# An expert's slots dealt over 128 partitions in another order: sixteen runs of four, then the other sixteen

## The chip, the cores and the metric

One core of one Trainium2 chip runs the whole block. The metric is device time in microseconds of that core, as the median of several executions. The kernel before takes 1084.87 us, the median of 3 runs (1083.3 to 1086.03).

## What is computed

One layer of a streaming encoder over 512 frames of width 1024: a projection, a gated branch and an attention branch, their merge, a norm, a mixture of experts, a per-layer embedding and a last norm. What matters here is the mixture: 64 experts, each token takes 8 of them, and each expert computes on the tokens that chose it.

```python
def moe_ffn(x, ...):                                   # 512 tokens, D = 1024, 64 experts
    _, eidx = lax.top_k(jnp.where(emask, sel, -jnp.inf), TOP_K)      # 8 experts for each token
    ...
    def expert_block(args):
        tok, e = args
        xb = x_pad[tok]                                # rows gathered
        hb = jax.nn.silu(xb @ w_gate[e]) * (xb @ w_up[e])
        return hb @ w_down[e]                          # rows added back into their tokens
```

## The kernel before, in words

Every engine has its own program; semaphores tie them together. A first part (up to about 400 us) does the projection, both branches, the norm and the routing. A last part (from about 1005 us) does the embedding and the last norm. Between them one loop goes over the 64 experts, one step for each.

**An expert's slots.** Each expert has 128 places (`CAP`), one for each partition. Its tokens, in order, are its slots 0, 1, 2 and so on, as many as chose it; the routing gives 40 to 94 tokens to an expert, 64 in the mean. Which partition takes which slot is a table, `slots`, made once on POOL at the start (lines 197 to 201). `one_hot` (line 1818) compares a token's slot with the table, a small matmul (`locate`, line 1575) turns that into a list with a token number for each partition, and partitions whose slot is not taken get a number past the end. Two lists follow, `get_idx` and `put_idx`.

**A step.** In the step of expert x the queues do this. SP issues the gate and up weights of expert x+2 and the down weights of expert x, 1 MB each (`load_half`, line 505; `load_down`, line 1529), each after VectorE has freed the buffer (four buffers for gate and up, two for down). POOL scatters expert x-3 and gathers expert x+3 (`scatter`, line 1975; `gather`, line 1963). Both are indirect DMAs with one 4 KB row for each partition; a partition whose number is past the end moves no row. The scatter adds into one of two DRAM tensors, for even and odd experts. ScalarE makes the high parts of the weights (line 1702 for gate and up, 1711 for down), VectorE the low parts (1854 and 1859), TensorE turns the gathered rows (1591), multiplies gate and up of expert x in two halves, turns h, and multiplies down of expert x-2, three matmuls for each product (467 to 469).

**The table before.** Column c is partition c. It is written as `(r h u g v)` with h = c div 64, u = (c div 32) mod 2, g = (c div 4) mod 8, v = c mod 4, so that a run is four neighbouring partitions, and there are 32 runs. The value is 8h + 16u + g + 32v. Slots 0 to 7 so go to the first partition of runs 0 to 7, slots 8 to 15 to runs 16 to 23 (partitions from 64 on), slots 16 to 23 to runs 8 to 15 (from 32 on), slots 24 to 31 to runs 24 to 31, and then the same again with the next partition of each run.

Of the kernel before, what the change touches and what calls it, by code (L numbers as in the profile page):

```python
# [172 lines left out]
def set_constants(nc, m, pool, base_set, constants_set, cap):  # L173

    nc.gpsimd.memset(m.ones_bf[:], 1.0).then_inc(base_set, 1)
    nc.gpsimd.memset(m.one_row[:], 1.0).then_inc(base_set, 1)
    nc.gpsimd.memset(m.ident[:], 0.0).then_inc(base_set, 1)
    nc.gpsimd.memset(m.ident_bf[:], 0.0).then_inc(base_set, 1)
    nc.gpsimd.memset(m.future_bf[:], 0.0).then_inc(base_set, 1)
    nc.gpsimd.memset(m.earlier_bf[:], 1.0).then_inc(base_set, 1)  # L180
    nc.gpsimd.memset(m.lower_grp[:], 1.0).then_inc(base_set, 1)
    nc.gpsimd.memset(m.eps[:], LN_EPS).then_inc(base_set, 1)
    nc.gpsimd.memset(m.far[:], FAR).then_inc(base_set, 1)
    pool.wait_ge(base_set, 9)
    for eye in (m.ident, m.ident_bf):
        nc.gpsimd.affine_select(out=eye[:], in_=eye[:], compare_op=ALU.not_equal, fill=1.0, base=0,
                                pattern=[[-1, P]], channel_multiplier=1)

    nc.gpsimd.affine_select(out=m.future_bf[:], in_=m.future_bf[:], compare_op=ALU.is_gt, fill=-1e30,
                            base=0, pattern=[[-1, P]], channel_multiplier=1)  # L190

    nc.gpsimd.affine_select(out=m.earlier_bf[:], in_=m.earlier_bf[:], compare_op=ALU.is_gt, fill=0.0,
                            base=0, pattern=[[1, P]], channel_multiplier=-1)

    nc.gpsimd.affine_select(out=m.lower_grp[:], in_=m.lower_grp[:], compare_op=ALU.is_gt, fill=0.0,
                            base=0, pattern=[[1, NGRP], [-1, NGRP]], channel_multiplier=0).then_inc(constants_set, 1)
    rounds = -(-SEQ // cap)
    parts = m.slots[:, 0:rounds * cap].rearrange("p (r h u g v) -> p r h u g v", r=rounds, h=2, u=2, g=8)
    for u in range(2):
        nc.gpsimd.iota(parts[:, :, :, u], pattern=[[cap, rounds], [8, 2], [1, 8], [32, 4]], base=16 * u,  # L200
                       channel_multiplier=0, allow_small_or_imprecise_dtypes=True)


def deviation(nc, m, t):
# [335 lines left out]
def mix_stage(nc, m, ps, stack, norm_semaphores, a, h0, ring, merged_parts, CAP):  # L540
# [78 lines left out]
    def gpsimd(pool):  # L619
        set_constants(nc, m, pool, base_set, constants_set, CAP)  # L620

        def keep_past(block, fill):
            return nc.gpsimd.affine_select(out=block, in_=block, compare_op=ALU.is_gt, fill=fill, base=0,
                                           pattern=[[-1, P]], channel_multiplier=1)

        for s in range(NT * HEADS):
            n = width(s)
            pool.wait_ge(neg_ready, s + 1)
            keep_past(m.sig_neg[:, s % 2, n - P:n], 1.0).then_inc(neg_masked, 1)
            pool.wait_ge(sig_ready, s + 1)  # L630
            keep_past(m.sig_pos[s % 4][:, n - P:n], 0.0).then_inc(pos_masked, 1)
# [1684 lines left out]
```

## Time and profile before

| | |
|---|---|
| median of 3 runs | 1084.87 us (1083.3 to 1086.03) |
| the profiled execution | 1083.55 us, its span 1081.8 us |
| TensorE busy | 1061.8 us, 98% |
| VectorE busy | 857.5 us, 79% |
| ScalarE busy | 720.4 us, 67% |
| GpSimd busy | 277.9 us, 26% |
| DMA | 294.55 MB, 272 GB/s in the mean |
| the loop over experts | from about 400 us to 1005 us |

A row of the page or of an answer names the line, the engine and the operation with its tiles. "Idle before" is the time in which that engine stood still just ahead of the instruction, and the name behind the arrow is what ended it. The engines called POOL, ACT, DVE, PE and SPq are GpSimd, ScalarE, VectorE, TensorE and the DMA queue of SyncE; PEld is TensorE's weight load.

### The profile page before, as it was taken

Reading aid. Unit: us, or ns where it says so; the run is one execution under the profiler, and the core shown is the slowest. Engines: PE = TensorE matmul, PEld = TensorE weight load, DVE = VectorE, ACT = ScalarE, POOL = GpSimd, SP = SyncE. Lnnn points to the kernel's source line nnn. Section 1 sums busy time; section 2 is a strip of 40 time slices with the busy share of each in tenths; the row PEclk is TensorE's granted clock in tenths of the full one; section 3 lists DMA queues with packets and bytes.
Section 4 is the critical chain, followed back from the end, with each engine's and each line's share of the span. In section 5 each row is a group of like instructions: output and inputs, shape, how many; then the busy total and the mean of one; then the engine's idle time right before and its main releaser. Section 6 shows DMA issues by size and latency. Waiting matters only on the chain.

```text
span 1081.8 us, 15896 instructions
## 1 busy us (share of the span) xinstructions
PE 1061.8 (98%) x5354; PEld 863.4 (80%) x5354; DVE 857.5 (79%) x903; ACT 720.4 (67%) x826; POOL 277.9 (26%) x238
## 2 busy tenths in 40 slices
PE   8999999999999999999999999999999999999996
PEld 5888877778878767888888888888888888888685
DVE  6834356662455779999999999999999999999476
ACT  3621235452233446898888899888889888888743
POOL 1000034420003221333333333333333333432101
PEclk9999999999999999999999999999999999999998
DMA  8442222113351869999999999999999999999821
GB/s 294 154 156 78 78 78 78 41 50 145 116 205 59 330 204 326 383 386 386 386 382 390 392 372 388 389 393 388 384 385 377 386 382 395 375 389 338 279 111 61
DMA packets 72062, 294.55 MB, mean 272 GB/s; under 512 B 14801, under 2 KB 17873, under 8 KB 47186
## 3 DMA queue, kind: packets, MB, share of 16 engines
q1 hardware_dynamic: 52432, 256.16, 60.2%
q0 software_dynamic: 19008, 35.71, 12.8%
q10 hardware_dynamic: 578, 2.10, 0.5%
q8 instruction: 26, 0.43, 0.2%
q14 instruction: 18, 0.15, 0.0%
HBM read 283.41 MB, written 44.04 MB: 303 GB/s over the span
## 4 chain that ended last, share of the span: by engine, by line
PE 94%; DVE 3%; ACT 1%; issue 1%; DMA 0%; DVEq 0%; SPq 0%; ACTq 0%
PE ps L467 27%; PE ps L469 26%; PE ps L468 26%; PE ps L1591 5%; PE ps L1615 1%; PE ps L1304 1%; PE ps L797 1%; PE ps L818 1%; PE ps L805 1%; ACT w_hi L428 1%; PE ps L357 1%; PE ps L2112 1%; DVE w_lo L451 1%; DMA ln_g<-in_ln_in_g 0%; DVE x_rows L344 0%
## 5 line engine op out<-in xcount | busy, mean ns | idle before, releaser
L1854 DVE TENSOR_TENSOR w_lo<-gu_raw,w_hi 128x2048 fp32r<-128x2048 f32 x128 | 292.4, 2285 | 4.8 <-ACT w_hi L1702 4.7
L1702 ACT ACTIVATE w_hi<-gu_raw 128x2048 fp32r<-128x2048 f32 x128 | 244.9, 1915 | 3.5 <-DMA gu_raw<-in_moe_w_up 3.5
L467 PE MATMUL ps<-w_hi,xgT_hi 128*128 128x512 f32 x512 | 200.4, 391 | 0.8 <-issue 0.8
L469 PE MATMUL ps<-w_hi,xgT_lo 128*128 128x512 f32 x512 | 199.8, 390 | 0.0
L468 PE MATMUL ps<-w_lo,xgT_hi 128*128 128x512 f32 x512 | 199.3, 389 | 0.0
L1859 DVE TENSOR_TENSOR dn_lo<-dn_raw,dn_hi 128x2048 fp32r<-128x2048 f32 x62 | 142.1, 2292 | 19.0 <-ACT dn_hi L1711 18.2
L1711 ACT ACTIVATE dn_hi<-dn_raw 128x2048 fp32r<-128x2048 f32 x62 | 118.8, 1916 | 0.0
L1963 POOL DMA_INDIRECT xg<-h_rows,get_idx x64 | 70.1, 1095 | 176.6 <-ACT get_idx L1729 149.2
L467 PEld LDWEIGHTS ps<-w_hi,xgT_hi 128*128 128x128 f32 x512 | 96.1, 188 | 22.2 <-issue 2.1
L468 PEld LDWEIGHTS ps<-w_lo,xgT_hi 128*128 128x128 f32 x512 | 96.1, 188 | 20.1 <-issue 0.5
L469 PEld LDWEIGHTS ps<-w_hi,xgT_lo 128*128 128x128 f32 x512 | 96.1, 188 | 20.1
L467 PE MATMUL ps<-dn_hi,hT_hi 128*128 128x512 f32 x256 | 106.4, 416 | 0.0
L1975 POOL DMA_INDIRECT odd_rows<-y,put_idx x32 | 70.4, 2199 | 128.0 <-ACT put_idx L1738 71.2
L1975 POOL DMA_INDIRECT residual_rows<-y,put_idx x32 | 70.5, 2202 | 123.7 <-ACT put_idx L1738 119.2
L469 PE MATMUL ps<-dn_hi,hT_lo 128*128 128x512 f32 x256 | 100.5, 393 | 0.0
L468 PE MATMUL ps<-dn_lo,hT_hi 128*128 128x512 f32 x256 | 99.7, 389 | 0.0
L428 ACT ACTIVATE w_hi<-raw 128x2048 fp32r<-128x2048 f32 x27 | 51.3, 1913 | 68.0 <-PE ps L469 67.8
L467 PE MATMUL ps<-act_hi,w_hi 128*128 128x512 f32 x224 | 90.0, 402 | 0.0
L469 PE MATMUL ps<-act_hi,w_lo 128*128 128x512 f32 x224 | 87.4, 390 | 0.0
L468 PE MATMUL ps<-act_lo,w_hi 128*128 128x512 f32 x224 | 87.4, 390 | 0.0
L1715 ACT ACTIVATE xgT_hi<-ps 128x1024 fp32r<-128x1024 f32 x64 | 65.7, 1027 | 31.8 <-PE ps L1591 31.7
L451 DVE TENSOR_TENSOR w_lo<-raw,w_hi 128x2048 fp32r<-128x2048 f32 x27 | 61.3, 2288 | 25.5 <-ACT w_hi L428 25.5
(231 smaller groups left out, 1928.8 us busy)
## 6 DMA issues: line engine op xcount, KB each, us to landing
gu_raw<-in_moe_w_gate SPq DMA_DIRECT2D x64, 1024.0 KB
gu_raw<-in_moe_w_up SPq DMA_DIRECT2D x64, 1024.0 KB
dn_raw<-in_moe_w_down SPq DMA_DIRECT2D x62, 1024.0 KB
raw<-in_w_in SPq DMA_DIRECT2D x17, 1024.0 KB, 5.0
h_rows<-x_rows SPq DMA_DIRECT2D x8, 512.0 KB, 2.8
raw<-in_w_out SPq DMA_DIRECT2D x4, 1024.0 KB, 5.0
ple_raw<-in_ple_w_gate SPq DMA_DIRECT2D x4, 1024.0 KB, 12.5
x_rows<-in_x SPq DMA_DIRECT2D x4, 512.0 KB, 9.9
```

The source lines that it names most:

```text
L428: self.nc.scalar.activation(self.m.w_hi[:, i % NSPLIT], self.raw[i % self.slots], ACT.Copy).then_inc(self.hi_split, 1)
L451: (unit or self.nc.vector).tensor_tensor(self.m.w_lo[:, i % NSPLIT], self.raw[i % self.slots], self.m.w_hi[:, i % NSPLIT].bitcast(F32), AL ...
L467: nc.tensor.matmul(out, x_hi, w_hi, start=first, stop=False)
L468: nc.tensor.matmul(out, x_hi, w_lo, start=False, stop=False)
L469: return nc.tensor.matmul(out, x_lo, w_hi, start=False, stop=last)
L1702: nc.scalar.activation(m.w_hi[:, 2 * x.b + half], m.gu_raw[:, 2 * x.b + half], ACT.Copy).then_inc(gu_hi, 1)
L1711: nc.scalar.activation(m.dn_hi[:, x.b], down_raw(x, at), ACT.Copy).then_inc(dn_hi, 1)
L1715: nc.scalar.activation(m.xgT_hi[:, x.b].rearrange("p (c n) -> p c n", c=2), x_banks(), ACT.Copy).then_inc(x_hi, 1)
L1854: nc.vector.tensor_tensor(m.w_lo[:, 2 * x.b + half], m.gu_raw[:, 2 * x.b + half], m.w_hi[:, 2 * x.b + half].bitcast(F32), ALU.subtract).th ...
L1859: nc.vector.tensor_tensor(m.dn_lo[:, x.b], down_raw(x, at), m.dn_hi[:, x.b].bitcast(F32), ALU.subtract).then_inc(dn_lo, 1)
L1963: nc.gpsimd.indirect_dma_start(out=m.xg[x.q][0:CAP], out_offset=None, in_=h1, in_offset=bass.IndirectOffsetOnAxis(ap=m.get_idx[x.q][0:CAP] ...
L1975: nc.gpsimd.indirect_dma_start(out=(acc_dram, acc_odd_dram)[x.b], out_offset=bass.IndirectOffsetOnAxis(ap=m.put_idx[x.q][0:CAP], axis=0), ...
```

## The change

The table is written as `(r u g v)` with u = c div 64 and g = (c div 4) mod 16, and its value is 16u + g + 32v. One iota writes it where two did. Slots 0 to 15 go to the first partition of runs 0 to 15 (partitions 0 to 63), slots 16 to 31 to runs 16 to 31, then the same with the next partition of each run. Slots are the same, tokens keep their slots, and each partition still holds one slot; nothing else reads the table but `one_hot`.

```diff
     rounds = -(-SEQ // cap)
-    parts = m.slots[:, 0:rounds * cap].rearrange("p (r h u g v) -> p r h u g v", r=rounds, h=2, u=2, g=8)
-    for u in range(2):
-        nc.gpsimd.iota(parts[:, :, :, u], pattern=[[cap, rounds], [8, 2], [1, 8], [32, 4]], base=16 * u,
-                       channel_multiplier=0, allow_small_or_imprecise_dtypes=True)
+    nc.gpsimd.iota(m.slots[:, 0:rounds * cap].rearrange("p (r u g v) -> p r u g v", r=rounds, u=2, g=16),
+                   pattern=[[cap, rounds], [16, 2], [1, 16], [32, cap // 32]], base=0, channel_multiplier=0,
+                   allow_small_or_imprecise_dtypes=True)
```

## Rows read from the trace of the kernel before

**Rows 1.** The page: span, engines, and DMA over 40 equal slices of the span.
```profile
span 1081.8 us, 15896 instructions
...
PE 1061.8 (98%) x5354; PEld 863.4 (80%) x5354; DVE 857.5 (79%) x903; ACT 720.4 (67%) x826; POOL 277.9 (26%) x238
...
DMA  8442222113351869999999999999999999999821
GB/s 294 154 156 78 78 78 78 41 50 145 116 205 59 330 204 326 383 386 386 386 382 390 392 372 388 389 393 388 384 385 377 386 382 395 375 389 338 279 111 61
```

**Rows 2.** Windows: us; busy PE, PEld, DVE, ACT, POOL; clock, DMA share, GB/s.
```profile
440.00:940.00 500.00, 500.00 (x2632) 423.49 (x2631) 481.93 (x421) 445.04 (x474) 172.48 (x106) 1.00 1.02 385
940.00:1005.00 65.00, 64.96 (x327) 54.12 (x326) 56.63 (x47) 55.50 (x58) 22.01 (x12) 1.00 1.00 365
```

**Rows 3.** The page: the chain of work that ended last, by engine.
```profile
PE 94%; DVE 3%; ACT 1%; issue 1%; DMA 0%; DVEq 0%; SPq 0%; ACTq 0%
```

**Rows 4.** Timeline of PE: start, us; the transposes of the gathered rows, one per expert.
```profile
600.97 1.04 PE L1591 MATMUL ps<-ident,xg 128*128 128x128 f32 x8
...
610.49 1.04 PE L1591 MATMUL ps<-ident,xg 128*128 128x128 f32 x8
...
952.77 1.04 PE L1591 MATMUL ps<-ident,xg 128*128 128x128 f32 x8
...
962.26 1.04 PE L1591 MATMUL ps<-ident,xg 128*128 128x128 f32 x8
...
972.08 1.04 PE L1591 MATMUL ps<-ident,xg 128*128 128x128 f32 x8
```

**Rows 5.** The page: DMA queues, packets, MB, share of 16 engines' span.
```profile
q1 hardware_dynamic: 52432, 256.16, 60.2%
q0 software_dynamic: 19008, 35.71, 12.8%
```

**Rows 6.** Timeline at 600 us: a load issued, low parts made, used; the split of that load.
```profile
600.50 0.33 SPq L505 DMA_DIRECT2D gu_raw<-in_moe_w_gate  x1
...
600.93 2.28 DVE L1854 TENSOR_TENSOR w_lo<-gu_raw,w_hi 128x2048 fp32r<-128x2048 f32 x1
...
604.82 0.19 PEld L467 LDWEIGHTS ps<-w_hi,xgT_hi 128*128 128x128 f32 x1
...
614.75 1.90 ACT L1702 ACTIVATE w_hi<-gu_raw 128x2048 fp32r<-128x2048 f32 x1
```

**Rows 7.** Waits of ACT from 440 to 940 us, all: us in total, times, longest.
```profile
ACT xgT_hi L1715 <- PE ps L1591: 26.2, 53, 0.5
ACT silu L1720 <- issue: 18.9, 34, 0.6
ACT silu L1720 <- PE ps L469: 9.9, 18, 0.6
```

**Rows 8.** Waits from 940 to 1000 us, of ACT for weights.
```profile
ACT w_hi L1702 <- DMA gu_raw<-in_moe_w_up: 3.5, 6, 0.9
```

**Rows 9.** Timeline of ACT: three of those six waits, the first, the longest, the last.
```profile
941.45 1.92 ACT L1702 ACTIVATE w_hi<-gu_raw 128x2048 fp32r<-128x2048 f32 x1 [0.38 <-DMA gu_raw<-in_moe_w_up]
...
961.03 1.92 ACT L1702 ACTIVATE w_hi<-gu_raw 128x2048 fp32r<-128x2048 f32 x1 [0.91 <-DMA gu_raw<-in_moe_w_up]
...
989.32 1.92 ACT L1702 ACTIVATE w_hi<-gu_raw 128x2048 fp32r<-128x2048 f32 x1 [0.71 <-DMA gu_raw<-in_moe_w_up]
```

**Rows 10.** Timeline of POOL at 600 us: a gather and a scatter are issued.
```profile
604.06 1.04 POOL L1963 DMA_INDIRECT xg<-h_rows,get_idx  x1 [2.27 <-ACT get_idx L1729]
609.03 2.28 POOL L1975 DMA_INDIRECT odd_rows<-y,put_idx  x1 [3.93 <-ACT y L1746]
```

**Rows 11.** Timeline of POOL: the table is written, and POOL's next work.
```profile
3.37 1.45 POOL L200 IOTA slots<- 128x256 f32 x2
...
138.76 1.53 POOL L623 TENSOR_SCALAR_AFFINE_SELECT sig_neg<-sig_neg 128x128 f32<-128x128 f32 x1 [133.94 <-ACT sig_neg L918]
```

## The prediction

> **What bounds the kernel now.** I read the page first. TensorE is busy 98% of the span [rows 1], and the chain that ended last is TensorE for 94% [rows 3]. So the first answer is TensorE. The second view is the slices of the DMA line: from slice 16 to 35 the DMA engines are as full as TensorE, at 372 to 395 GB/s [rows 1]. The change touches only the loop over experts, so I took the windows of that stretch. From 440 to 940 us TensorE is busy 500.00 of 500 us at full clock, and the DMA share is 1.02 at the same time [rows 2]. (Over 1, since packets of two queues overlap in their records.) This stage has two bounds at once, and the question is which has room.
>
> TensorE's beat is seen at the transposes of the gathered rows, one group for each expert: 600.97 and 610.49 us, so 9.52 us for an expert [rows 4]. At 952.77 and 962.26 it is still 9.49; the next one comes 9.82 us later [rows 4]. That step alone is longer than the beat.
>
> The room of the DMA side is seen at one load. The gate weights issued at 600.50 us are split by ScalarE at 614.75 [rows 6]. A load so has 14.25 us to land without anyone waiting. Up to 940 us ScalarE never waits for a DMA: the three entries for that stretch name none [rows 7]. From 941.45 on it does, 6 times, 3.5 us in all, 0.91 at most [rows 8, 9]. The loads at the end are as late as may be, while those of 400 us earlier were not. The beat is constant, so the queue of loads has grown all the while: a DMA engine is served a little less than it is asked for. The room is used up at 940 us, some seven experts before the end. What such a wait costs TensorE is less: the half that comes second is ready when VectorE has made its low part, at 600.93 + 2.28 = 603.21 us, and TensorE loads its first weights of that expert at 604.82 [rows 6], so 1.6 us of lateness are free. With 0.91 used, TensorE lost 9.82 - 9.52 = 0.3 us in one step [rows 4, 9].
>
> **The change part by part.** *The iota.* One instruction in place of two on POOL, 1.45 us for both, and then POOL is idle for 133.94 us until 138.76 [rows 11]. Nobody waits for the table before the loop. Worth 0; without the cover it would be at most 1.45 us either way.
>
> *The comparison, the lists, the turned rows.* `one_hot` reads the same table shape, the matmuls multiply all 128 columns, whichever hold tokens. Same instructions, same sizes: 0.
>
> *Where the rows lie.* This is the whole change. A gather and a scatter move 4 KB for each taken slot, and one DMA is divided over 16 engines by its partitions, 8 for each engine. So the table sets how many rows each engine moves. How many bytes move in all, and the 1 MB loads, stay as they are. Which 8 partitions share an engine is not printed by any view. I chained the trace's single packet records by their starts and ends: on one engine a gather is up to four rows and then up to four more, and the second four hold fewer rows just when the expert has no slot 16 further on. By the old table that is the run 32 partitions up. I take it that an engine has runs k and k + 8 of a half (partitions 4k to 4k+3 and 32 further).
>
> Then, in the old order, engine k (0 to 15) holds slots k, k+16, k+32 and so on: any 16 slots in a row are one for each engine. In the new order engine k of the lower eight holds slots k and k+8 of each 32, engine 8+k slots 16+k and 24+k. An expert of 48 tokens gives 3 rows to each engine before, and 4 to eight engines and 2 to the other eight after. Multiples of 32 are equal in both. I worked out the tokens of the 64 experts from the reference's inputs (40 to 94, 4096 in all, so 256 rows for each engine in the mean) and added up. Before, the fullest engines have 287, 282, 276 and 270 rows, the emptiest 226. After, they have 300, 294, 289, 287, 284, 280, 276 and 274, and the other eight 243 down to 210. The fullest one gets 13 more.
>
> *The price of a row.* The software queue has 12.8% of 16 engines' span for 35.71 MB [rows 5]. That is 0.128 x 1081.8 = 138.5 us for each engine, for 35.71 MB / 16 / 4096 B = 545 rows: 0.254 us a row, the stubs of empty partitions and the adding included. Each slot is gathered once and scattered once: 0.51 us. The nearest other row is the hardware queue, 60.2% for 256.16 MB [rows 5]: 651 us for 16.0 MB, 0.041 us for each KB, so 0.167 us for 4 KB. This is the lower bound, as for a row that costs no more than its bytes; I take the software queue's, since these are its rows.
>
> *The sum.* 13 more rows x 0.51 = 6.6 us of work more for the fullest engine. Of them, 2 come in the first 16 experts (73 before, 75 after), before its queue has begun to lag; they fall into its idle time, -1.0 us. The rest adds to the lag. The old lag just used up the room, so the new one passes it; by the growth of 11 x 0.51 = 5.6 us the last loads would be that much too late. What is left of the free lateness, 1.6 - 0.9 = 0.7 us, goes off: **+5.0 us**. It appears on ScalarE first (line 1702 waits for the loads), then VectorE's low part, then the first matmuls of an expert; what is late next is the issue of the following loads, which wait for that low part, so the lag holds at the room and does not grow on. Gathers and scatters are not on this path: a gather issued at 604.06 us [rows 10] is for three experts on and is turned two steps of 9.52 us later.
>
> From the profiled execution, 1083.55 us (its span 1081.8 and 1.75 around it), this makes 1088.5 us; that execution is 1.3 us under the median, so I give 1084.87 + 5.1 = **1090.0 us**.
>
> Ends of this case: if the growth before the 33rd expert is absorbed too (6 of the 13 rows), 7 x 0.51 - 0.7 = 2.9 us. With the low price of a row (0.33 for gather and scatter) 11 x 0.33 - 0.7 = 2.9 us as well. At the upper end nothing is absorbed and the 0.7 us are not there, 6.6 us, and the second and third engine (12 and 13 more rows) end late by turns with the first, some 1 to 1.5 us: 8 us. So 1088 to 1093.
>
> The Trainium skill (DMA: Bandwidth & Descriptors, The descriptor swizzle) gives the division outright: engine 8 x (partition div 64) + (partition div 4) mod 8. The packet records agree; by it the old table is the one that deals round all sixteen engines.
>
> **The rivals.** *Not slower, a shared limit.* If the loads are held by something all engines share, then rows moved from one engine to another cost nothing: what one does more the other does less, and the sum is 4096 rows as before. For it: the rate is flat at 372 to 395 GB/s [rows 1]. Against it: then all parts of a load would end about together, and the share of 1.02 [rows 2] says that each engine is itself full. It decides if the lag is the same on all engines. Time: 1084.9 us, +0. The skill's memory rule is of this kind (same page, Specifications, about 358 GB/s for a core from HBM); the trace runs at 385 [rows 2], above it, so that figure isn't the wall here.
>
> *Not what it says: the other division.* If an engine had runs 64 partitions apart, the two orders would change places: 300 rows before, 287 after, and the lag would shrink by 6.6 us. TensorE can give back only what it lost, about 0.3 us [rows 4]: 1084.5 us. If it had neighbouring runs, both orders give 314: +0. My packet reading speaks against both.
>
> *Slower by more: the slow engine is another.* Had two engines a handicap of their own, the rows that count are theirs. In the lower half engine 7 goes from 258 to 274, 16 x 0.51 = +8.2, and the free 0.7 goes off: 1092.4 us. In the upper half engine 15 goes from 226 to 210, and the lag shrinks. The skill (same page, Latency and other measured facts) says that engines 7 and 15 are usually slower, which would give this case. The packet records speak against it: the late packets belong to an engine with the most rows.
>
> *Slower by much more: waits that add up.* ScalarE works in order. A load late by 2 us or more holds up its splits, the scaling of y and with it the scatter, so the step is longer than the lateness. The point from which it decides is lateness over the 1.6 us; with half of the 64 steps late and 0.3 us for each on top, 32 x 0.3 = 10 us more: 1099 us. Against it: ScalarE has 55 us of idle time in 500 [rows 2, 7], most of it before TensorE's results, in which it catches up.
>
> **How the numbers follow.** The forecast's case 0.67; shared limit 0.09; other division, or a lag that is absorbed, 0.10; another slow engine 0.06; waits that add up 0.05; faster by another way 0.03. The predicted time is the first case's. The range takes its ends of 1088 to 1093, the slow-engine case with 1.5 us above it, and goes down to 1085.5, the upper part of the cases without change (their middle is 1084.9, and three runs before spread over 2.7 us). A measurement here can tell about 0.3%, 3.3 us, from no change. Slower by more than that: most of the first case (its part under 3.3 us is 0.06) and both slower ones, 0.72. Within: 0.25. Faster: 0.03, as TensorE has no idle time in the loop to give back.
>
> **What would show it.** Right: the waits of line 1702 for the weights begin long before 941 us, between 680 and 760, and are far over 3.5 us in all; the distance between groups of transposes goes over 9.52 us in such steps, and TensorE is under 500.00 us busy in 500; the DMA share stays near 1 while GB/s fall a little; the software queue keeps 35.71 MB. Everything before 400 us is unchanged but for one iota. Wrong: no earlier waits (then the division is another or the limit shared), or waits without longer steps (then ScalarE has more room than 0.7 us), or more time outside the loop.

## The result, and the profile after

The new order takes 1089.93 us, the median of 6 runs (1088.34 to 1091.52). The kernel before, now also with 6 runs, takes 1083.5 us (1082.67 to 1086.03), a little under the 1084.87 of the first three. The ratio is 1.0055 (95% interval 1.0044 to 1.0066): slower by 6 us. On another chip the new order gave 1.0065 (1.0051 to 1.0079). A ratio is worked out from all runs of both kernels and need not be the quotient of the two medians beside it; where a difference in us is given below, it is that of the medians.

The page after answers to [rows 1], [rows 3] and [rows 5]:

```profile
span 1087.6 us, 15895 instructions
...
PE 1064.8 (98%) x5354; PEld 862.5 (79%) x5354; DVE 858.4 (79%) x903; ACT 722.4 (66%) x826; POOL 275.5 (25%) x237
...
q1 hardware_dynamic: 52432, 256.16, 60.4%
q0 software_dynamic: 19008, 35.71, 12.7%
...
PE 84%; DMA 7%; DVE 4%; ACT 2%; issue 2%; POOL 0%; DVEq 0%; ACTq 0%; SPq 0%; POOLq 0%
```

One instruction fewer (the iota), the same packets and the same bytes in both queues. What is new is a DMA in 7% of the chain, which had 0% [rows 3]. (In a second profile of the same kernel it is 19%, so the share itself is rough.) The windows answer to [rows 2]; the line by itself is the kernel before, over the same 70 us:

```profile
440.00:940.00 500.00, 499.20 (x2618) 420.65 (x2615) 480.47 (x421) 445.15 (x472) 170.00 (x105) 1.00 1.02 384
940.00:1010.00 70.00, 68.03 (x335) 55.69 (x334) 58.79 (x48) 57.38 (x60) 22.08 (x12) 1.00 0.99 348
```

```profile
940.00:1010.00 70.00, 69.96 (x352) 58.41 (x351) 58.65 (x48) 58.16 (x63) 23.17 (x13) 1.00 1.00 364
```

TensorE, which was busy for 500.00 and 69.96 us of them, has gaps of 0.8 and 2.0 us; the clock is as it was, and the DMA share nearly so. ScalarE's waits for weights, which had been 6 with 3.5 us at the end of the loop [rows 7, 8], are these from 660 to 1000 us, and from 440 to 660 us still none:

```profile
ACT w_hi L1701 <- DMA gu_raw<-in_moe_w_up: 20.1, 32, 1.4
...
ACT w_hi L1701 <- DMA gu_raw<-in_moe_w_gate: 4.2, 7, 1.4
```

The first of them is at 665.11 us; before it was at 941.45 [rows 9]:

```profile
661.65 1.92 ACT L1701 ACTIVATE w_hi<-gu_raw 128x2048 fp32r<-128x2048 f32 x1
...
665.11 1.92 ACT L1701 ACTIVATE w_hi<-gu_raw 128x2048 fp32r<-128x2048 f32 x1 [0.37 <-DMA gu_raw<-in_moe_w_up]
```

And the transposes, one group for each expert, no longer come every 9.52 us as in [rows 4]; here are distances of 9.97, 10.20 and 9.61 us (TensorE's lines in between left out):

```profile
705.08 1.04 PE L1590 MATMUL ps<-ident,xg 128*128 128x128 f32 x8
...
715.05 1.04 PE L1590 MATMUL ps<-ident,xg 128*128 128x128 f32 x8
...
725.25 1.04 PE L1590 MATMUL ps<-ident,xg 128*128 128x128 f32 x8
...
734.86 1.04 PE L1590 MATMUL ps<-ident,xg 128*128 128x128 f32 x8
```

### The profile page after: what moved, and what is told of

Read it like the earlier page. It is cut to its first block, busy times and chain, and to the rows that moved or that the text cites. A ratio compares the mean times of both kernels' runs of the same rounds, so it can differ in the third digit from the quotient of the medians.

```text
span 1087.6 us, 15895 instructions
## 1 busy us (share of the span) xinstructions
PE 1064.8 (98%) x5354; PEld 862.5 (79%) x5354; DVE 858.4 (79%) x903; ACT 722.4 (66%) x826; POOL 275.5 (25%) x237
## 3 DMA queue, kind: packets, MB, share of 16 engines
q1 hardware_dynamic: 52432, 256.16, 60.4%
## 4 chain that ended last, share of the span: by engine, by line
PE 84%; DMA 7%; DVE 4%; ACT 2%; issue 2%; POOL 0%; DVEq 0%; ACTq 0%; SPq 0%; POOLq 0%
PE ps L466 24%; PE ps L468 23%; PE ps L467 23%; DMA gu_raw<-in_moe_w_up 6%; PE ps L1590 4%; PE ps L1303 1%; DMA odd_rows<-y,put_idx 1%; PE ps L1614 1%; DVE w_lo L1853 1%; PE ps L796 1%; PE ps L817 1%; PE ps L804 1%; PE ps L356 1%; ACT w_hi L1701 1%; DVE w_lo L450 1%
## 5 line engine op out<-in xcount | busy, mean ns | idle before, releaser
L450 DVE TENSOR_TENSOR w_lo<-raw,w_hi 128x2048 fp32r<-128x2048 f32 x27 | 61.3, 2287 | 25.6 <-ACT w_hi L427 25.6
```

The lines of the kernel that those rows point to most:

```text
L450: (unit or self.nc.vector).tensor_tensor(self.m.w_lo[:, i % NSPLIT], self.raw[i % self.slots], self.m.w_hi[:, i % NSPLIT].bitcast(F32), AL ...
```

## The experiments

The theory on trial: a DMA engine that has more rows over the 64 experts falls behind TensorE's beat; its part of each 1 MB load comes last; once it is later than the room allows, the loop runs at its pace. All kernels below are the kernel before or the new one with another table, unless told; "rows" are those of the fullest engine in 64 experts, 256 in the mean. They are counted from the reference's tokens with the division that the prediction names; no view prints them.

**Exchanged halves** (is it the number of rows, or which engines have them?).

```diff
-                   pattern=[[cap, rounds], [16, 2], [1, 16], [32, cap // 32]], base=0, channel_multiplier=0,
+                   pattern=[[cap, rounds], [-16, 2], [1, 16], [32, cap // 32]], base=16, channel_multiplier=0,
```

> The new order with its halves exchanged: slots 0 to 15 go to the first partition of runs 16 to 31 (partitions 64 to 127), slots 16 to 31 to runs 0 to 15. The rows for each engine are the same sixteen numbers, now with the eight heavy ones (300 to 274) on the engines of the upper half. Theory (the number of rows of the fullest engine sets the lag, all engines being alike): the same as the new order, some 6.4 us over the kernel before, so 1089 to 1091 us, with waits of ScalarE for gate and up weights from about 680 us on. Rival (engines of the lower half, or one of them, are slow for a reason of their own, and the rows only bring it out): the slow engine now has 210 to 243 rows in place of 274 to 300 and 258 to 287 before, the waits go, and the time is that of the kernel before or under it, 1083 us.

Measured: 1090.78 us against 1084.5, ratio 1.0065 (1.0051 to 1.0078). It is as slow as the new order (the same ratio, 1.0065). Engines 8 to 15 lag as readily as 0 to 7, so a handicap of the lower half is out. A like handicap of engines 7 and 15 is not, since the exchange swaps their 274 and 210 rows with each other; that rival falls with the orders with one heavy engine, below.

**A longer beat** (does the loss come through the lag?). In the old and in the new order the eight transposes are done twice:

```diff
-            for k in range(KD):
+            for k in list(range(KD)) * 2:
                 last = nc.tensor.transpose(ps[:, XT + k // 4, (k % 4) * CAP:(k % 4 + 1) * CAP],
```

> The kernel before (old order) with the eight transposes of the gathered rows done twice into the same place, which only lengthens TensorE's beat by about 0.88 us for an expert: 9.52 + 0.88 = 10.4 us, 56 us over 64 experts, so some 1139 us. DMA work stays. With the same change in the new order it is a pair; see there.

> The new order with the eight transposes done twice, as in the other kernel of the pair. Theory: the new order costs time only because its fullest engine needs more than TensorE's beat. With a beat of 10.4 us that engine too keeps up (9.52 us plus 0.1 to 0.2 us of lag for an expert before), no lag grows, ScalarE waits for no weights, and the loop of old and new order take the same time: 1139 us, a difference under 1 us, at most 2 if the last scatter after the loop is later by itself. Rival (the new order is slower in some way that has nothing to do with the lag, as a later gather, a longer scatter or TensorE reading other partitions): the difference stays at 6 us.

Measured: 1139.97 us (1139.53 to 1141.2) for the old and 1139.96 us (1139.09 to 1140.57) for the new order. The difference of 6 us is gone altogether. These are all the waits of ScalarE from 440 to 1045 us in the new order with the long beat; none is for a DMA:

```profile
ACT xgT_hi L1714 <- PE ps L1590: 80.8, 58, 1.4
ACT silu L1719 <- PE ps L468: 31.6, 58, 0.6
```

So nothing in the order costs by itself, neither the gather nor the scatter nor what TensorE reads. It costs only where loads are late.

**Even out the sum over experts** (is it the sum, or each lopsided DMA?). Two kernels use a second table for odd experts:

```diff
+            start = SEQ if x.b == 1 and isinstance(x.r, int) else x.r * CAP
             nc.vector.tensor_tensor(m.onehot[:, x.b],
-                                    m.slots[:, bass.ds(x.r * CAP, CAP)].unsqueeze(1).to_broadcast([P, NT, CAP]),
+                                    m.slots[:, bass.ds(start, CAP)].unsqueeze(1).to_broadcast([P, NT, CAP]),
```

The first is the old order, with engine 15 - k in place of k for odd experts:

```diff
+    mirror = m.slots[:, SEQ:SEQ + P].rearrange("p (h u g v) -> p h u g v", h=2, u=2, g=8)
+    for u in range(2):
+        nc.gpsimd.iota(mirror[:, :, u], pattern=[[-8, 2], [-1, 8], [32, 4]], base=15 + 16 * u,
+                       channel_multiplier=0, allow_small_or_imprecise_dtypes=True)
```

> The old order for even experts, and for odd experts the same with engine k's slots on engine 15 - k (a second table, in the unused end of the same tile, two more iotas at the start). What one expert leaves over for engine 0 the next leaves over for engine 15: 251 to 259 rows for each engine, 256 in the mean. Theory: the fullest engine has 28 rows fewer than in the kernel before, 14 us of work less, its queue never lags by the room, ScalarE waits for no weights in the loop. TensorE's beat of 9.52 us stays the bound, and only the 0.3 us lost at the end come back, and some of the last scatter's time: 1082 to 1083.5 us, the kernel before at about 1083.5. Rival (late loads cost the old order more than its ScalarE waits show): under 1081 us. Rival (shared limit): the waits of ScalarE at 941 to 990 us stay, 3.5 us, and the time is the same as before.

Measured: 1082.61 us (1082.25 to 1083.08) against 1084.5, ratio 0.9987 (0.9978 to 0.9996). ScalarE waits for no weights in the loop:

```profile
ACT silu L1724 <- PE ps L473: 32.0, 58, 0.6
ACT xgT_hi L1719 <- PE ps L1595: 29.1, 59, 0.5
ACT y L1750 <- PE ps L473: 2.4, 1, 2.4
```

A shared limit is out: with the same bytes in sum the waits of the kernel before [rows 8] went. The lag in the queue is seen in the pages, too, in the median time of a load from its issue to its landing. First the new order, then the evened one:

```profile
gu_raw<-in_moe_w_gate SPq DMA_DIRECT2D x64, 1024.0 KB, 13.7
gu_raw<-in_moe_w_up SPq DMA_DIRECT2D x64, 1024.0 KB, 14.5
```

```profile
gu_raw<-in_moe_w_gate SPq DMA_DIRECT2D x64, 1024.0 KB, 8.4
gu_raw<-in_moe_w_up SPq DMA_DIRECT2D x64, 1024.0 KB, 8.8
```

The prediction read the room as 14.25 us [rows 6]: the new order's loads stand at it, the evened order's are more than 5 us inside.

The second is the new order for even experts and the one with exchanged halves for odd ones:

```diff
+    nc.gpsimd.iota(m.slots[:, SEQ:SEQ + P].rearrange("p (u g v) -> p u g v", u=2, g=16),
+                   pattern=[[-16, 2], [1, 16], [32, 4]], base=16, channel_multiplier=0,
+                   allow_small_or_imprecise_dtypes=True)
```

> The new order for even experts, the new order with exchanged halves for odd experts (a second table in the unused end of the tile, one more iota). Each single gather and scatter is as lopsided as in the new order, eight engines heavy, but the heavy eight change with each expert: 273 rows for the fullest in 64 experts, under the 287 of the old order. Theory (the sum over experts counts, as the queue carries the lag from one to the next): no waits for weights in the loop, 1082.5 to 1084 us, the kernel before or a little under it. Rival (a single lopsided gather or scatter costs by itself, through its own latency): as slow as the new order, 1090 us.

Measured: 1082.95 us, ratio 0.9989 (0.9980 to 0.9998), no wait for weights, and landings at 8.8 and 9.0 us. It can't be told apart from the evened order. Two orders that each lose 6 to 7 us lose nothing by turns. The lag is a sum over experts, carried in the queue from one to the next.

**More rows** (how much does a row cost?). Slots 2k and 2k+1 on engine k, from the kernel before:

```diff
-        nc.gpsimd.iota(parts[:, :, :, u], pattern=[[cap, rounds], [8, 2], [1, 8], [32, 4]], base=16 * u,
+        nc.gpsimd.iota(parts[:, :, :, u], pattern=[[cap, rounds], [16, 2], [2, 8], [32, 4]], base=u,
```

> A third order: slots 2k and 2k+1 of each 32 on engine k, so that an expert's last slots fill one engine after the other. The fullest engine has 314 rows in 64 experts (then 303, 296, 289, 280), against 300 in the new and 287 in the old order; 4096 in all as ever. Theory: each row over the old 287 costs 0.51 us once the room is gone. Against the new order 14 rows more, 4 of them in the first 16 experts: 10 to 14 x 0.51 = 5 to 7 us, so 1095 to 1097 us, waits of ScalarE from about 600 us on. Rival (all engines share a limit and the new order is slower by something else, such as its last scatter): no slower than the new order, 1090 us. Rival (an engine's division is by neighbouring runs, or 64 apart): then this order is no worse than 300 or 287 rows, 1083 to 1090 us.

Measured: 1102.73 us (1100.16 to 1106.54), ratio 1.0188 (1.0168 to 1.0207). The sign is as expected, the size is not: 18.2 us for 27 rows (20 us by the ratio), over the 13.8 us that 0.51 us a row allows. Under either other division of the rival this order would have been about as fast as the kernel before or faster (287 rows in place of 300, or 310 in place of 314); both are out. And slots 8k to 8k+7 on engine k:

```diff
+        nc.gpsimd.iota(parts[:, :, :, u], pattern=[[cap, rounds], [64, 2], [8, 8], [1, 4]], base=4 * u,
```

> A fourth order, made to be lopsided: slots 8k to 8k+7 on engine k. An expert of 64 tokens puts 8 rows on each of the eight engines of the lower half and none on the others. The five fullest engines have 512 rows in 64 experts. Theory: 512 - 287 = 225 rows more than in the kernel before, at 0.51 us 115 us, less what fits into the beat at first and into the room: 98 to 115 us, so 1182 to 1199 us, every step waiting for weights. If a row costs only its bytes at the rate of the weight loads (0.33 us for both ways): 74 us, 1158 us. Rival (shared limit): within 1% of the kernel before.

Measured: 1193.95 us (1192.86 to 1195.05), 109.5 us for 225 rows, 0.49 us for a row, within what was expected. So one order costs more than its rows, and the more lopsided one does not. One thing that differs besides the maximum is how many engines are near it.

**One heavy engine** (the fullest alone, or how many there are?). The old order, but engine 0 has slots 0 and 8 of each 32 as in the new one, and engine 8 has 16 and 24:

```diff
     for u in range(2):
-        nc.gpsimd.iota(parts[:, :, :, u], pattern=[[cap, rounds], [8, 2], [1, 8], [32, 4]], base=16 * u,
-                       channel_multiplier=0, allow_small_or_imprecise_dtypes=True)
+        for h in range(2):
+            nc.gpsimd.iota(parts[:, :, h, u, 1:8], pattern=[[cap, rounds], [1, 7], [32, 4]], base=16 * u + 8 * h + 1,
+                           channel_multiplier=0, allow_small_or_imprecise_dtypes=True)
+            nc.gpsimd.iota(parts[:, :, h, u, 0], pattern=[[cap, rounds], [32, 4]], base=8 * u + 16 * h,
+                           channel_multiplier=0, allow_small_or_imprecise_dtypes=True)
```

> The old order, but engine 0 holds slots 0 and 8 of each 32 as in the new one, and engine 8 slots 16 and 24. So one engine has 300 rows as in the new order, and all others what they had or less: 282, 276, 270 and down, where the new order has 294, 289, 287, 284, 280, 276, 274. Theory (the fullest engine alone sets the lag): as slow as the new order, +6 us, 1090 to 1091 us. Rival (the number of heavy engines counts too, as one engine's late part is waited for and then another's): clearly under it, +2 to +4.5 us, 1086.5 to 1089 us.

> The new order as it is, on the same chip as the three others, so that they are compared with it directly: 1089.9 us, some 6 us over the kernel before.

Measured on one chip: 1095.33 us (1092.62 to 1096.73) for the one heavy engine, 1091.09 us (1090.21 to 1092.13) for the new order with eight, 1084.1 us before. The ratios are 1.0102 (1.0086 to 1.0118) and 1.0065 (1.0051 to 1.0079). The rival, that several heavy engines add up, is refuted in its sign: one alone costs 11.2 us and eight together 7.0 us. The theory, that the fullest alone sets the lag, holds in so far as one is enough; it does not give the size. And a handicap of engines 7 and 15 is out: here they have 258 and 226 rows as in the kernel before, and the kernel is slower all the same.

The same with 314 rows, slots 0 and 1 on engine 0 and 16 and 17 on engine 1:

```diff
-        nc.gpsimd.iota(parts[:, :, :, u], pattern=[[cap, rounds], [8, 2], [1, 8], [32, 4]], base=16 * u,
-                       channel_multiplier=0, allow_small_or_imprecise_dtypes=True)
+        nc.gpsimd.iota(parts[:, :, 1, u], pattern=[[cap, rounds], [1, 8], [32, 4]], base=16 * u + 8,
+                       channel_multiplier=0, allow_small_or_imprecise_dtypes=True)
+        nc.gpsimd.iota(parts[:, :, 0, u, 2:8], pattern=[[cap, rounds], [1, 6], [32, 4]], base=16 * u + 2,
+                       channel_multiplier=0, allow_small_or_imprecise_dtypes=True)
+        nc.gpsimd.iota(parts[:, :, 0, u, 0:2], pattern=[[cap, rounds], [16, 2], [32, 4]], base=u,
+                       channel_multiplier=0, allow_small_or_imprecise_dtypes=True)
```

> The same with 314 rows: in the old order engine 0 holds slots 0 and 1, engine 1 slots 16 and 17; the next fullest is 276. The order with pairs on each engine (314, 303, 296, 289) took 18.2 us over the kernel before, where 27 rows at 0.51 us are 13.8 us at most. This kernel tells what the surplus was. Theory 1 (a lone engine at the limit costs its rows and no more): +11 to +13.8 us, 1095 to 1098 us. Theory 2 (once loads are late, the weight packets themselves take longer, on whatever engine is the last): +18 us again, 1102 us. Rival (several heavy engines add up): well under 1095 us.

Measured: 1109.69 us (1104.41 to 1110.91), ratio 1.0223 (1.0199 to 1.0248): +25.6 us, more than either theory had. It is also more than the 18.2 us of the pairs, but that was another chip, and the two intervals (from 1.0199, and up to 1.0207) overlap. Engines 7 and 15 again have their old rows. The chain is a quarter loads, and the hardware queue's same packets take longer:

```profile
span 1107.9 us, 15900 instructions
...
q1 hardware_dynamic: 52432, 256.16, 60.3%
q0 software_dynamic: 19008, 35.71, 12.6%
...
PE 58%; DMA 27%; DVE 8%; ACT 4%; issue 2%; DVEq 0%; SPq 0%; ACTq 0%; POOLq 0%
```

60.3% of 1107.9 us is 668 us of packets for each engine in the mean, against 651 us before [rows 5]. Two more kernels were to tell where this surplus comes from. One engine with slots 0 to 7 and so 512 rows, all others with 206 to 266:

```diff
     for u in range(2):
-        nc.gpsimd.iota(parts[:, :, :, u], pattern=[[cap, rounds], [8, 2], [1, 8], [32, 4]], base=16 * u,
-                       channel_multiplier=0, allow_small_or_imprecise_dtypes=True)
+        for piece, base, groups in ((parts[:, :, 1, u], 15, 8), (parts[:, :, 0, u, 1:8], 8, 7)):
+            nc.gpsimd.iota(piece, pattern=[[cap, rounds], [1, groups], [15, 4]], base=base + 60 * u,
+                           channel_multiplier=0, allow_small_or_imprecise_dtypes=True)
+        nc.gpsimd.iota(parts[:, :, 0, u, 0], pattern=[[cap, rounds], [1, 4]], base=4 * u,
+                       channel_multiplier=0, allow_small_or_imprecise_dtypes=True)
```

> One engine has 8 slots of every expert, 0 to 7, so 512 rows, and all others 206 to 266. In the lopsided order with 512 rows on each of the five fullest engines the kernel took 109.5 us over the kernel before, 0.49 us for each of the 225 rows over 287; a lone engine with 314 rows took 25.6 us, 0.95 us for each of 27. Theory 1 (the lone engine costs its rows, and the 25.6 us had another cause): as the lopsided order, +105 to +115 us, 1189 to 1199 us. Theory 2 (when the other engines run dry between loads, weight packets take longer, on the late engine too, and with one late engine fifteen run dry): clearly more, over +130 us, 1215 us or later, with the hardware queue's packets, the same 52432, taking longer in sum than in any order so far.

Measured: 1247.76 us (1240.01 to 1249.72), ratio 1.1492 (1.1449 to 1.1535): +163.4 us where several engines with as many rows each cost 109.5. The packets of the hardware queue take 58.3% of 1245.6 us, 726 us, the longest of all. Both are as theory 2 has it; whether the late engine's own packets are the longer ones is looked at in the last section:

```profile
span 1245.6 us, 15900 instructions
...
q1 hardware_dynamic: 52432, 256.16, 58.3%
```

TensorE is busy for 479 of the 560 us from 440 to 1000 us here, and its granted clock is 0.96 in the mean, where it was 1.00; whether a part of the 163 us is that, no run tells. And the order with one engine at 314 rows with the long beat of 10.4 us:

```diff
-            for k in range(KD):
+            for k in list(range(KD)) * 2:
```

> The order with one engine at 314 rows, which took 25.6 us over the kernel before, with TensorE's transposes of the gathered rows done twice, a beat of 10.4 us. Theory (all of the loss comes through loads that are late against the beat): with the longer beat the engine with 4.9 rows an expert keeps up as well, no waits for weights, and the time is that of the two other kernels with the long beat, 1140 us, within 1 us. Rival (the surplus over the price of the rows is something that such an order does to every gather or load by itself): part of the 25.6 us stays, at least 5 us, 1145 us or more.

Measured: 1140.07 us (1139.64 to 1140.44), as the two others with that beat (1139.97 and 1139.96). The whole 25.6 us, rows and surplus, comes through late loads.

## Why the prediction was right, point by point

*The reading of the bounds* held. TensorE was at its bound and the DMA side had used up its room at 941 us. Both sides were tested: a longer beat takes the whole difference away, and 28 rows less on the fullest engine take the waits away.

*The division over engines* held: an engine has two runs of four partitions, 32 apart. Had it been 64 apart, the new order would have been the better one; had it been neighbouring runs, nothing would have changed. The pairs, the lopsided order and the two evened ones were made by the same division, and all moved the way that it says.

*Where the time went* was as told: line 1701 first, then the first matmuls of an expert. The waits were forecast to begin between 680 and 760 us and began at 665; the loop then runs near its old beat for long stretches and loses in two places, 1.5 us from about 695 to 745 us and 3.0 us after 915 us. Why there, no run tells.

*The sum* gave 11 x 0.51 - 0.7 = 4.9 us, which the prediction rounds to +5.0 and then adds as 5.1; measured are 6.4, and 7.0 us on the other chip. That the medians agree to 0.1 us is luck in part: the forecast was put on a median of before that was 1.4 us high. In the loop alone, from the first to the last group of transposes, the profiled executions give 602.55 us before and 609.37 us for the new order run again beside the one heavy engine:

```profile
388.27 1.16 PE L1591 MATMUL ps<-ident,xg 128*128 128x128 f32 x8 [0.51 <-ACT sh_hT L1334]
...
990.82 1.04 PE L1591 MATMUL ps<-ident,xg 128*128 128x128 f32 x8
```

```profile
387.53 1.16 PE L1590 MATMUL ps<-ident,xg 128*128 128x128 f32 x8 [0.51 <-ACT sh_hT L1333]
...
996.90 1.04 PE L1590 MATMUL ps<-ident,xg 128*128 128x128 f32 x8
```

That is 6.8 us, nearly all of the 7.0 us there. In the first profile of the new order the loop grew by less, 4.7 us, and the part after it by 1.8 us, 91.0 to 92.8; but between the evened order and the one by turns, where no load is late, that part differs by 1.2 us as well (91.1 and 92.3), so it is not put down to the order. The step that was too small is the price of a row together with what was taken off it: 13 rows at 0.51 us are 6.6 us, and 1.0 us for the first experts and 0.7 us for the free lateness were taken off. The measured 6.4 to 7.0 leave nothing to take off. The price itself was sound: single packets of the trace last 159 ns for a gathered row and 327 ns for a scattered one (medians from 440 to 940 us), 0.49 us together, so 6.3 us for 13 rows. Whether those terms are zero, or are there and made up for by the surplus that the later kernels show, the runs don't tell.

*What was wrong* is a term that I had with the wrong sign. I let the second and third heavy engine add 1 to 1.5 us at the upper end. One heavy engine alone costs 11.2 us and eight cost 7.0: between these two orders, company makes it cheaper. In the new order the price of a row came out at 0.49 to 0.54 us, that of the queue's row; in the order with one heavy engine it was 0.86 us. That the forecast was made for an order of the first kind is luck: nothing in its working told the two kinds apart.

*The rivals.* Shared limit: refuted, as the evened order loses its waits. Other division: refuted. Another slow engine: a slow lower half is refuted by the exchanged halves, slow engines 7 and 15 by the orders with one heavy engine, which leave the rows of both as they were and cost 11.2 and 25.6 us. Waits that add up: not needed in the new order. In the orders with one heavy engine more is lost than the rows make, and there no run separates waits that add up from another cause; for them this rival stands.

*The iota*: one in place of two, 1.28 us in place of 1.45 [rows 11], with POOL idle behind it as before.

## What to carry to other kernels

Where loads run close to a compute bound, count what each DMA engine moves over the whole loop, not in one transfer: a queue carries a small excess from one step to the next, and 4.5% more rows on the fullest engine (300 against 287) cost 0.6% of the kernel, or 1.0% where one engine alone had them. Indirect DMAs of which only some partitions move a row are where such an excess comes from; deal the rows so that leftovers fall on other engines each time, by a second table for every other step. And before such an order is tuned, ask for the room: with a beat of 10.4 us in place of 9.52 the three orders that were tried, the one that had lost 25.6 us among them, took the same time.

## What the runs showed of the hardware

*A late engine costs more when it has far more rows than the next.* Per row over 287 in the fullest engine: 0.49 to 0.54 us in the new order, 0.67 with pairs, 0.86 and 0.95 with one heavy engine at 300 and 314, 0.73 with one at 512, and 0.49 with five at 512. What goes beyond 0.51 us a row, by the medians, follows the distance from the fullest engine to the next one: none with five at 512 (distance 0), about 0 in the new order (6 rows), 4.4 us with pairs (11), 4.6 and 11.8 us with one at 300 and 314 (18 and 38), 49 us with one at 512 (246). This is an order of six points, partly from different chips, and not a cause.

*Weight packets take longer when engines are not fed without a break.* The hardware queue moves the same 52432 packets in every kernel here. Their time for each engine in the mean, share times span, is 651 us before [rows 5], 650 in the evened order (60.1% of 1080.8), 657 in the new one, 668 with one engine at 314, 726 with one at 512. With the long beat and the old order, where nothing is late, it is 691:

```profile
span 1138.0 us, 16920 instructions
...
q1 hardware_dynamic: 52432, 256.16, 60.7%
```

That is 6% longer for the same bytes. The DMA engines have pauses there: from 440 to 940 us fewer than 16 packets are open at once in 19% of the time, against 3% before. An 8 KB weight packet lasts 309 ns in the median of either kernel; the longer mean comes from more packets over 400 ns, 9% in place of 2%.

The single packets of the kernel with one engine at 512 show where such packets are. In 15 stretches of the loop the others had run dry and one packet alone was open, and then at least seven others began within half a microsecond. Those new packets lasted 879 ns in the median (188 packets). On the engine that had been at work all along, packets can be followed, as each begins 3 or 4 ns before the last one ends: all 42 of them lasted 309 ns. So the engines that start again together are the ones with long packets, and the late engine, as far as it can be followed, is not slowed in these moments.

This speaks against the plain explanation of the surplus, that the late engine's own packets take longer. Nor does the mean over 16 engines bear it out: the lopsided order has 709 us (59.4% of 1193.3) and no surplus. What makes one late engine cost more than its rows stays open.

*No handicap of single engines.* The Trainium skill (DMA: Bandwidth & Descriptors, Latency and other measured facts) has engines 7 and 15 as usually slower. In this kernel such a handicap sets no time: with one heavy engine at 314 rows both keep the 258 and 226 rows of the kernel before, and 25.6 us are lost; in the evened order they have 257 and 258, and the waits are gone. Whether they are slower by a little, no run tells. The division of a transfer over the engines is as that page's section The descriptor swizzle states, here for indirect DMAs too.
